# Sixteen slices of a background product moved between the stretches of a preparation stage

**Profile.** How to read it: one execution, slowest core, us unless ns; L and a number is a source line. 1 busy time by engine, 2 the same in 40 slices (tenths; PEclk the granted TensorE clock), 3 DMA queues, 4 the chain that set the end, 5 groups by cost and what they waited for, 6 DMA issues and landing times. The chain is left out here.

```text
span 3221.9 us, 44129 instructions
## 1 busy us (share of the span) xinstructions
PE 3135.7 (97%) x18472; PEld 2504.5 (78%) x18472; DVE 1736.8 (54%) x2498; ACT 1241.7 (39%) x1819; POOL 205.1 (6%) x241
## 2 busy tenths in 40 slices
PE   8999999999999999999999999999999999999998
PEld 6888886777788886877777788886777777788886
DVE  3446755555654455686877533334874334543435
ACT  4333333233533333323664332323574324342323
POOL 0000100121100000000000000000302420000000
PEclk9999999999999999999999999999999999999999
DMA  4335531000232363332003233332222011233332
GB/s 139 98 98 177 170 102 59 21 2 8 92 97 94 97 222 126 122 99 79 27 1 105 81 102 98 98 105 72 81 89 80 27 36 66 66 105 97 95 97 72
DMA packets 75510, 282.22 MB, mean 88 GB/s; under 512 B 8368, under 2 KB 8496, under 8 KB 74288
## 3 DMA queue, kind: packets, MB, share of 16 engines
q1 hardware_dynamic: 75312, 279.39, 26.7%
HBM read 273.07 MB, written 6.29 MB: 87 GB/s over the span
## 5 line engine op out<-in xcount | busy, mean ns | idle before, releaser
L172 DVE TENSOR_TENSOR wlo<-raw,whi 128x1024 fp32r<-128x1024 f32 x447 | 553.1, 1238 | 1108.9 <-ACT whi L167 1108.8
L167 ACT ACTIVATE whi<-raw 128x1024 fp32r<-128x1024 f32 x447 | 473.1, 1059 | 1107.5 <-PE ps L196 1103.1
L194 PE MATMUL ps<-h_hi,wlo 128*128 128x512 f32 (+1 forms) x1824 | 725.7, 398 | 22.1 <-DVE wlo L172 12.0
L196 PE MATMUL ps<-h_hi,whi 128*128 128x512 f32 (+1 forms) x1824 | 708.5, 388 | 0.0
L195 PE MATMUL ps<-h_lo,whi 128*128 128x512 f32 (+1 forms) x1824 | 708.4, 388 | 0.0
L194 PEld LDWEIGHTS ps<-h_hi,wlo 128*128 128x128 f32 x1824 | 344.7, 189 | 105.6 <-issue 26.1
L195 PEld LDWEIGHTS ps<-h_lo,whi 128*128 128x128 f32 x1824 | 345.0, 189 | 71.3 <-issue 5.3
L196 PEld LDWEIGHTS ps<-h_hi,whi 128*128 128x128 f32 x1824 | 344.6, 189 | 70.6
L194 PE MATMUL ps<-mid_hi,wlo 128*128 128x512 f32 (+1 forms) x680 | 263.0, 387 | 0.0
L196 PE MATMUL ps<-mid_hi,whi 128*128 128x512 f32 (+1 forms) x680 | 262.8, 387 | 0.0
L195 PE MATMUL ps<-mid_lo,whi 128*128 128x512 f32 (+1 forms) x680 | 262.8, 387 | 0.0
(11 more groups left out here) (657 smaller groups left out, 4792.0 us busy)
## 6 DMA issues: line engine op xcount, KB each, us to landing
raw<-in_wstream SPq DMA_DIRECT2D x447, 512.0 KB, 3.5
mod_ring<-in_wmod SPq DMA_DIRECT2D x48, 512.0 KB, 4.4
c_rows<-in_c_rows SPq DMA_DIRECT2D x3, 1024.0 KB, 6.2
x<-in_x_t SPq DMA_DIRECT2D x4, 512.0 KB, 7.6
x_saved<-x SPq DMA_DIRECT2D x1, 2048.0 KB, 10.1
x<-x_saved SPq DMA_DIRECT2D x1, 2048.0 KB, 8.0
mix_saved_d<-x SPq DMA_DIRECT2D x1, 2048.0 KB, 9.0
out<-x SPq DMA_DIRECT2D x8, 256.0 KB, 2.1
```

The costliest lines, as they stand in the source:

```text
L167: act.activation(k.whi[:, n % SPLIT, :], k.raw[:, n % RAW, :], ACT.Copy).then_inc(k.hi_ready, 1)
L172: dve.tensor_tensor(k.wlo[:, n % SPLIT, :], k.raw[:, n % RAW, :], k.whi[:, n % SPLIT, :].bitcast(F32), ALU.subtract).then_inc(k.split_read ...
L194: pe.matmul(out, wlo, hi, start=first, stop=False)
L196: return pe.matmul(out, whi, hi, start=False, stop=last)
```

**Old kernel.**

| | before |
|---|---|
| median of three runs | 3222.72 us |
| profiled execution, its time | 3223.73 us |
| profiled execution, its span | 3221.9 us |
| TensorE busy | 3135.7 us (97%) |
| VectorE busy | 1736.8 us (54%) |
| ScalarE busy | 1241.7 us (39%) |
| granted TensorE clock, mean | 0.995 |
| the preparation stage | about 481.7 to 576.5 us of the span |

**Reference program.**

```python
p = h @ w_in[l]
p_rw, p_diff = p[..., :SHIFT_COLS], p[..., SHIFT_COLS:]
q_d, k_d, v_d = _split(p_diff, DIFF_COLS)          # 12 tiles of 128 columns: the background product
...
logw = -jax.nn.softplus(-(w0 + jnp.tanh(p_wd) @ w_up)) - 0.5
decay = jnp.exp(-jnp.exp(logw.astype(f32)))
iclr = jax.nn.sigmoid(a0 + p_ad @ a_up)
kk = (p_k * k_k).reshape(B, T, H, N).astype(f32)
kk = kk * lax.rsqrt(jnp.maximum(jnp.sum(kk * kk, -1, keepdims=True), 1e-24))
k = p_k * (1.0 + (iclr - 1.0) * k_a)
...
y = y + jnp.sum(r_h * k_h * r_k.astype(f32), -1, keepdims=True) * v_h
```

**Patch.** The 96 slices are dealt over the seven places in other counts. The first place stays at 12 slices; the second and third go from 24 to 16 each; the four places in the loop's rounds go from 9 to 13 each. No instruction is added or removed.

```diff
-    gaps = bg.gaps(12, 24, 24, 9, 9, 9, 9)
+    gaps = bg.gaps(12, 16, 16, 13, 13, 13, 13)
```

**After the run.** Change in run time: +0.18%.

| | before | after |
|---|---|---|
| median | 3220.87 us (20 runs, 3219.05 to 3225.24) | 3227.53 us (20 runs, 3224.61 to 3230.56) |
| ratio after to before | | 1.0018, 95% interval 1.0012 to 1.0025 |
| profiled execution, span | 3221.9 us | 3225.5 us |
| first bonus product of the loop starts | 537.83 us | 527.48 us |
| preparation stage ends (last eviction) | 576.5 us | 582.8 us |

What follows compares the result with a forecast made beforehand. TensorE was taken to bound the long stretches, VectorE the loop's rounds before, and late chunks or TensorE's work the rounds after. Terms -11.0, +11.4 and +2.7 gave +3.1 us: 3225.8 us, between 3221.5 and 3231.

Steps and rivals of the forecast that it cites:

- within 0.2%: Whole kernel: 3225.8 us forecast, counted as the same time as before, chance 0.86; faster 0.04, slower 0.10.
- the second round: Loop's second round: TensorE's own work, 7.1 us for nine slices, 2.7 for four more, 1.7 of filler: 11.6 us.
- The loop starts 16 x 0.685 = 11.0 us earlier: Long stretches ahead of the loop: TensorE bounds at 0.685 us a slice; sixteen slices leave, so 11.0 us are gained.
- First round 14.8 us: Loop's first round: late high part 9.4 us after the bonus product, then 5.4 us to the next one.
- its way to the other side: First round's TensorE idle stretch, about 3 us, lowers its clock: thirteen slices 8.9 us longer, about 3234.7 us; slower: chance 0.10.
- Third round 13.4 us: Loop's third round: late high part 8.0 us after the bonus product, then 5.4 us to the next one.
- the last round's late chunk 2.7 us later: Loop's last round: its late chunk comes four slices later, adding 2.7 us.
- The sum: Preparation stage: -11.0 for the earlier loop, +11.4 for three rounds, +2.7 for the last chunk, together +3.1 us.
- Stages behind it unchanged: Stages after the preparation stage: taken to keep their time, so the kernel takes 3225.8 us.

**Why the prediction was right in mechanism and short in size.**

The prediction was 3225.8 us, with a range of 3221.5 to 3231, and "within 0.2%" as the likely outcome. The kernel took 3227.53 us against 3220.87, inside the range. The mechanism held; one term of the sum, the second round, was too small.

**Main cause.** The counts in the changed line deal 96 slices, three products of TensorE each, over seven places of the preparation stage: three ahead of its closing loop, and one in each of the loop's four rounds. Eight slices make a chunk of this background work; after a chunk's last slice ScalarE makes the high part of a later chunk's weights (L167), then VectorE the low part (L172) and the eviction (L2180). Each round of the loop opens with TensorE's bonus product (L1424), whose operand VectorE makes just before (L1489). The kernel became about 6 us slower because moving sixteen slices into the rounds changed where chunks end within a round. In the first and the third round a chunk now ends so late (slice 12 and slice 10 of 13) that VectorE, whose program is in order, waits for the high part made behind it before it prepares the operand of TensorE's next bonus product; TensorE in turn waits for that, 3.00 and 1.64 us. When VectorE did the low part and the eviction of these two late chunks behind that operand, and nothing else was changed, the kernel went from a ratio of 1.0018 to 0.9999 (3221.61 us). When the kernel before was dealt 12, 8, 8, 8 slices in the rounds instead of 9 each, so that a chunk ended with the last slice of every round and no slice left the long stretches, it took 3236.95 us against 3221.91, 15 us more.

**The loop starts 16 x 0.685 = 11.0 us earlier, at 0.685 us for each slice taken out ahead of it: held.** Its first bonus product starts at 527.48 instead of 537.83 us, in a trace whose stage itself began 0.85 us later (VectorE's first operation at 481.3 instead of 480.5 us), so the gain is 11.2 us.

**First round 14.8 us, from a late high part 9.4 us after the round's bonus product and 5.4 us from there to the next one: held.** The high part starts at 536.83, 9.35 us after the bonus product at 527.48, and the next bonus product at 542.19, 5.36 us later: 14.7 us.

**Second round 11.6 us, TensorE's own work: this is the step that failed.** It took 556.57 - 542.19 = 14.4 us. The work was as counted, but TensorE's clock was down at 1.2 GHz when its 3.0 us without work ended, and the bonus product, 2.08 us instead of 1.12, and the three slices behind it ran at that clock. The prediction had this as its way to the other side and priced it at 8.9 us for thirteen slices; the clock stayed low for only part of the round, and it cost 2.8 us. With three more filler products in the idle stretch, and no other change, the clock stayed at 1.00 in the trace and the round took 11.6 us, the value forecast. The Trainium skill, page "TensorE: Matmul & The Clock Gate", section "What's actually happening", has the gate at half rate or full rate and nothing between, as TensorE has lately been idle or busy; the trace agrees, with products 0.42 us apart in the low stretch and 0.23 behind it.

**Third round 13.4 us, again from a late high part, and the last round's late chunk 2.7 us later: held.** 569.84 - 556.57 = 13.3 us, and the last high part starts 579.88 - 569.84 = 10.04 us after its bonus product, against 7.34 before.

**The sum.** Measured in the stage: -11.2 + (14.7 + 14.4 + 13.3 - 28.4) + 2.7 = +5.5 us, where 28.4 us is three rounds of before and +3.1 was forecast. The difference is the 2.8 us of the clock, less 0.4 us of small differences in the other terms. The medians differ by 6.7 us, and the ratio's interval (0.12 to 0.25% of 3221 us) is 3.9 to 8.1 us, so the stage explains the outcome within that interval. That the time forecast, 3225.8 us, came within 1.7 us of the measured one is partly luck: it was counted from 3222.72 us, the median of three runs, which lay 1.85 us above that of twenty, and this hid part of a change that was forecast at +3.1 us and measured at +6.7.

**Stages behind it unchanged: held within what one trace varies.** The profiled spans differ by only 3.6 us although the stage ends 6.3 us later. Of the 2.7 us between these, 1.7 us is another lowered clock, just behind the stage, in the profiled run of before and not in that of after. The stretch from the next stage's start to the same later point, before:

```profile
577.00:588.50 11.50, 11.11 (x76) 8.62 (x76) 2.96 (x16) 3.74 (x11) 0.00 (x0) 0.85 0.14 45
```

and after:

```profile
583.30:593.10 9.80, 9.40 (x76) 7.42 (x76) 2.93 (x15) 3.42 (x11) 0.00 (x0) 1.00 0.15 52
```

Both come behind the same 1.84 us of idle time; the same work took 1.7 us more at a mean clock of 0.85. The traces of the three experiments have this wait too, and a clock of 1.00 in the 9.8 us behind it, so the lowered one was seen in one trace of five. This is why the twenty runs, not the two traces' spans, give the size. Whether such a stretch falls more often before than after was not tried.

**What to carry to other kernels.**

When background work is cut into chunks whose completion needs other engines, count where each chunk ends inside a round before counting how many slices the round holds: here VectorE, in order, stood 3.41 us at a late chunk's low part while the operand of the next bonus product came behind it in its program. Put the operand that another engine waits for ahead of the completion of a late chunk. And a wait that leaves TensorE idle may have to be charged for the clock behind it too: here a wait of 3.0 us cost 2.8 us more, and one of 1.64 us nothing.

**What was not expected of the hardware.**

A wait of 3.00 us ahead of one product was followed by a stretch at 1.2 GHz (mean clock 0.79 over the round), three waits of 3.68 us, in the kernel whose rounds were dealt 12, 8, 8, 8 slices, likewise (0.88, 0.88 and 0.85), while waits of 1.64 and 0.47 us in the loop of the changed kernel were not. The wait of 1.84 us at the stage's end was followed by it in one trace (0.85) and not in four others. So the idle time alone does not decide it. The cost of a lowered clock was 2.8 us in the round where filler products took it away, and by estimate about 1.5 us in two others (13.6 us against the 12.1 worked out for full speed: 6.7 to the late high part and 5.4 behind it). Both are well below the 8.9 us of a whole round's thirteen slices at half rate. The 2.08 us of each bonus product at the low clock, against 1.12, is the quickest sign of it in a timeline.
